# The state scan of a hybrid encoder: gram and by-token products of a chunk in one product per stationary operand

## The chip, the cores and the metric

The kernel runs on one core of one Trainium2 chip. The metric is the device time of one execution in microseconds (us). TensorE (PE) does the matrix products, VectorE (DVE) and ScalarE (ACT) the elementwise work and the copies out of PSUM, GpSimd (POOL) prepares arrays beside them, SyncE (SP) issues the DMAs.

## The reference

One encoder layer is applied to two sequences, 1024 and 256 tokens, with D_MODEL = 1024. It mixes tokens in two branches, a neighbourhood attention and an RWKV-7 scan, merges them with gates and ends with a squared-ReLU MLP. The change lies in the scan, which the reference states token by token, for two directions and eight heads of width 64:

```python
def step(S, inp):
    r_t, w_t, k_t, v_t, a_t, b_t = inp
    sa = jnp.einsum('zdhij,zdhj->zdhi', S, a_t)
    S = S * w_t[..., None, :] + sa[..., :, None] * b_t[..., None, :] + v_t[..., :, None] * k_t[..., None, :]
    y = jnp.einsum('zdhij,zdhj->zdhi', S, r_t)
    return S, y
```

Here `a` is minus the normalised key, `b` the normalised key times the learning rate, `k` the key, `r` the receptance, `w` the decay.

## The kernel before

The stages follow one another: input projections, attention, the scan (`scan_mixer`), gates and projections, MLP. In the scan, time is cut into chunks of C = 64 tokens. Two heads share the 128 partitions (64 rows each), so there are CT = 4 pairs of heads. Of each pair, NB = 5 blocks of BT = 256 tokens are worked through, in both directions at once (`u` = 0 and 1). A block `q` (20 of them) holds GR = 4 groups `g`, one chunk of each direction in each. The groups are taken two at a time: a half-step `t` (0 to 40) inverts the triangular systems of groups `ga`, `gb` and at the same time runs the state recurrence of the two groups before (`sa`, `sb_` of block `qs`) and makes the arrays of the two groups after (the same `sa`, `sb_` of block `qa`).

For a group the parts are these.

- **Gram products** (`gram_products`, L422): the keys `b` and `k`, each stationary, times `a` and `r` side by side, so 128 columns. Four products of attention type per direction and head go to the bank GRAM_BANK.
- **By-token products** (`by_token`, L435, L438, and L442 for the values `v` at their first use): the same keys again, stationary, times the identity (for `b` its negative), 64 columns each, into TOK_BANK. They turn the arrays so that tokens are rows.
- **Start** (`begin`, L953, L957, L961, then `turn`, L967) on VectorE: masks the first gram block and forms the matrix to be inverted and its transpose. **Mask** (L946) masks the three other gram blocks. **Token copy** (L794 values, L795) on ScalarE copies the by-token products.
- **Levels** 0 to 4: `level_q` (L465), then VectorE's `join` (L1058), then `level_xy` (L477, L481), then ScalarE's `level_copy` (L815, at level 4 L818). `flip` (L451) turns a block ahead of level 0, with ScalarE's `flip_copy` (L810).
- **State**: `state_in` (L494, L499), `p_copy` on ScalarE (L822), `solved` (L510), `u_copy` (L826), `state_out` (L520, L523), `outputs` (L532 to L539).

In some half-steps **norm pieces** run as well (`side`): products L545, L550 or L556 into TOK_BANK or GRAM_BANK, and for each a VectorE or ScalarE operation that must have read the bank before the next array product writes it (`taken`).

The order of the instructions on each engine is the order of the program: every engine has its own loop over `t`, written out by hand, and they meet in semaphores only. So what a wait holds up is all that stands behind it on that engine. On TensorE, one half-step reads: q0, state_in(sa), xy0, solved, side 0, lora, q1, state_out, outputs, xy1, gram(sa), state_in(sb_), q2, side 1, by_token(sa), solved, xy2, state_out, wait for the mask, side 2 and 5, q3, outputs, side 3, gram(sb_), xy3, q4, side 4, by_token(sb_), xy4, flips. GpSimd's `prepare` (L299 to L338) writes the arrays a, r, b, k of the next block, gated by `x1_ready`, which the transpose L967 raises.

Of the kernel before, what the change touches and what calls it, by code (L numbers as in the profile page):

```python
# [6 lines left out]
ACT = mybir.ActivationFunctionType  # L7
# [3 lines left out]
P = 128  # L11
# [10 lines left out]
CT = 4  # L22
# [39 lines left out]
CS_N = CS_I + 2 * C  # L62
# [65 lines left out]
def scan_mixer(nc, lora, params, cn_scan, w_proj, ident, ones, mean, by_heads, by_row, sT, ob, regions, wb, wb_raw):  # L128

    with ExitStack() as ctx:  # L130
# [3 lines left out]
        def sem(n):  # L134
# [5 lines left out]
        gmask = cs[:, CS_G:CS_G + 2 * 4 * C]  # L140
        first = cs[:, CS_F:CS_F + 2 * C].rearrange("p (u t) -> p u t", u=2)
        joins = cs[:, CS_L:CS_L + LEVELS * 2 * C].rearrange("p (l t) -> p l t", l=LEVELS)
        eye, neg_eye = cs[:, CS_I:CS_I + C], cs[:, CS_I + C:CS_I + 2 * C]
# [12 lines left out]
        AR = [sb(f"sc_ar{n}", [P, 4, 2, BT]) for n in range(2)]  # L156
# [30 lines left out]
        flips_out = ps[:, GRAM_BANK, 0:HALF * C].rearrange("p (g t) -> p g t", g=HALF)  # L187
        flip_out = [ps[:, GRAM_BANK, g % HALF * C:(g % HALF + 1) * C] for g in range(GR)]
        p_out, u_out = apart(P_BANK, 0), apart(P_BANK, C)
        o_out, s_out = units(P_BANK, 2 * C, C), units(U_BANK, 2 * C, C)  # L190
        gram_out, tok_out = units(GRAM_BANK, 0, 4 * C), units(TOK_BANK, 0, 3 * C)
# [7 lines left out]
        first_b = sem("first_b")  # L199
        gram, masked, ai_ready, y1_ready, tok_ps, tok_ready = (  # L200
            sem("gram"), sem("masked"), sem("ai"), sem("y1"), sem("tok_ps"), sem("tok"))
# [69 lines left out]

        def side_step(t):

            return divmod(t // 2 - 1 if t % 2 == 0 else t // 2, NB)
# [15 lines left out]
        def _(pool):  # L290
            own = Steps(pool, prep_own)

            def prepare(q):
                ct, i = divmod(q, NB)
                a, r, b, k = (AR[q % 2][:, n, :, :] for n in range(4))
# [5 lines left out]
                if q >= 2:  # L301
                    pool.wait_ge(tok_ps, (q - 1) * GR)
# [37 lines left out]
            def prepare_first():  # L340
                r, b, k = (AR[0][:, n, :, :] for n in (1, 2, 3))
# [57 lines left out]
        def _(pe):  # L399
# [13 lines left out]
            def gram_products(q, g):  # L413
                n = q * GR + g
# [3 lines left out]
                x = AR[q % 2]  # L418
                for u in range(2):
                    for m, lhs in enumerate((2, 3)):  # L420
                        for rows in heads:
                            last = nc.tensor.matmul(  # L422
                                gram_out[rows, u, m * 2 * C:(m + 1) * 2 * C], x[rows, lhs, u, chunk(u, g)],
                                x[rows, 0:2, u, chunk(u, g)], start=True, stop=True)
                last.then_inc(gram, 1)

            def by_token(q, g):
                ct, i = divmod(q, NB)
                n = q * GR + g
                if n:  # L430
                    pe.wait_ge(tok_ready, n)
                x = AR[q % 2]
                for u in range(2):
                    for rows in heads:
# [1943 lines left out]
```

## Time and profile before

| | |
|---|---|
| time, median of 3 runs | 2531.3 us (2530.77 to 2533.07) |
| the profiled execution's own time | 2532.67 us |
| its span | 2530.9 us |
| TensorE busy (matmul) | 2416.8 us, 95% |
| VectorE, ScalarE, GpSimd busy | 1150.4, 727.4, 792.7 us |
| mean granted TensorE clock | 0.986 |
| products L465, L481, L477 (levels) | 3200, 3200, 2560 records |

The time of the profiled execution is the span and 1.8 us around it. The scan lies between about 808 and 1443 us of the span, its regular part from 835 to 1437 us. A matmul in float32 leaves two records in the trace, so "x16" in a row is 8 products. The trace models the end of a matmul: records overlap, and the distance between two starts tells more than a duration.

### The profile page before, as it was taken

To read this page: it belongs to the slowest core of one execution; us is meant where nothing else is said; L and a number is where in the kernel's file an instruction comes from. 1 tells how busy PE (TensorE), PEld (TensorE's weight loads), DVE (VectorE), ACT (ScalarE), POOL (GpSimd) and SP (SyncE) were. 2 spreads that over 40 slices of the span, in tenths; PEclk is the share of its full clock that TensorE was granted. 3 is DMA by queue.
4 is the path that set the end of the run, shared out by engine and by line. 5 is a ranking of instruction groups with operands and counts; after the bars stand their busy time and mean duration, and the time that the engine had idled before them with its cause. 6 is when DMAs were issued, how large, how long until landed. Compare 5 with 4: busy or idle time off the path is not lost. (4 is left out here: it accounts for less than half of the span.)

```text
span 2530.9 us, 62972 instructions
## 1 busy us (share of the span) xinstructions
PE 2416.8 (95%) x27732; PEld 2031.2 (80%) x27732; DVE 1150.4 (45%) x2492; ACT 727.4 (29%) x1812; POOL 792.7 (31%) x623
## 2 busy tenths in 40 slices
PE   7999999999997899999999799999999999999997
PEld 6885688888886788887888678888888888888886
DVE  3107820001324566666766554564444444444445
ACT  5117721111112555546455442211100011100014
POOL 3222122222231334333343272043332243232234
PEclk9999999999998899999999999999999999999998
DMA  6201022121111000000000062211101111111114
GB/s 170 54 26 40 10 88 75 67 75 54 42 34 52 3 4 4 4 4 4 4 4 4 3 261 105 96 55 34 42 34 34 51 34 42 40 36 34 34 67 150
DMA packets 39870, 124.92 MB, mean 49 GB/s; under 512 B 11568, under 2 KB 11568, under 8 KB 38448
## 3 DMA queue, kind: packets, MB, share of 16 engines
q1 hardware_dynamic: 39600, 120.90, 14.1%
q8 instruction: 221, 3.62, 0.6%
q14 instruction: 49, 0.40, 0.1%
HBM read 96.24 MB, written 20.97 MB: 46 GB/s over the span
## 5 line engine op out<-in xcount | busy, mean ns | idle before, releaser
L2199 DVE TENSOR_TENSOR ff_f<-ff_f,ff_ps 128x512 f32<-128x512 f32 x300 | 205.8, 686 | 173.3 <-PE ff_ps L98 173.3
L2107 ACT ACTIVATE ff_rl<-ff_ps 128x512 f32<-128x512 f32 (+1 forms) x96 | 50.6, 527 | 748.0 <-PE ff_ps L98 748.0
L2230 DVE TENSOR_TENSOR ff_sq<-ff_rl 128x512 f32<-128x512 f32 (+1 forms) x96 | 124.4, 1296 | 265.3 <-ACT ff_rl L2107 264.8
L1058 DVE TENSOR_TENSOR sc_q<-sc_ps,sc_cs 128x128 f32<-128x128 f32 x400 | 99.2, 282 | 196.6 <-PE sc_ps L465 194.5
L1974 POOL TENSOR_TENSOR ff_wd0h<-ff_wdr,params 128x1024 fp32r<-128x1024 f32 x16 | 30.3, 1895 | 459.6 <-DMA ff_wdr<-in_w_down 344.0
L815 ACT ACTIVATE sc_xy<-sc_ps 128x256 f32<-128x256 f32 x320 | 116.7, 387 | 175.2 <-PE sc_ps L481 172.6
L481 PE MATMUL sc_ps<-sc_xy,sc_q 64*64 64x64 f32 x3200 | 151.1, 221 | 7.2 <-DVE sc_q L1058 6.2
L98 PE MATMUL ff_ps<-hh,ff_wu1h 128*128 128x512 f32 (+1 forms) x384 | 136.0, 354 | 0.0
L98 PE MATMUL ff_ps<-hl,ff_wu1h 128*128 128x512 f32 (+1 forms) x384 | 136.0, 354 | 0.0
L98 PE MATMUL ff_ps<-hh,ff_wu1l 128*128 128x512 f32 (+1 forms) x384 | 135.8, 354 | 0.0
L98 PE MATMUL ff_ps<-hh,ff_wu0l 128*128 128x512 f32 (+1 forms) x384 | 135.8, 354 | 0.0
L98 PE MATMUL ff_ps<-hh,ff_wu0h 128*128 128x512 f32 (+1 forms) x384 | 135.8, 354 | 0.0
L98 PE MATMUL ff_ps<-hl,ff_wu0h 128*128 128x512 f32 (+1 forms) x384 | 135.8, 354 | 0.0
L481 PEld LDWEIGHTS sc_ps<-sc_xy,sc_q 64*64 64x64 f32 x3200 | 127.8, 138 | 9.8 <-DVE sc_q L1058 7.0
L465 PEld LDWEIGHTS sc_ps<-sc_xy,sc_ai 64*64 64x64 f32 x3200 | 77.5, 134 | 62.1 <-issue 28.7
L477 PE MATMUL sc_ps<-sc_q,sc_xy 64*64 64x64 f32 x2560 | 119.9, 233 | 6.2 <-DVE sc_q L1058 3.8
L1787 DVE TENSOR_TENSOR gp_gm<-gp_sg,gp_ps 128x512 f32<-128x512 f32 (+1 forms) x24 | 14.4, 599 | 245.2 <-PE gp_ps L98 245.2
L98 PE MATMUL ff_ps<-ff_wd0h,ff_gh 128*128 128x512 f32 x320 | 124.7, 390 | 1.1 <-DVE ff_f L2201 1.1
L98 PE MATMUL ff_ps<-ff_wd0l,ff_gh 128*128 128x512 f32 x320 | 124.6, 389 | 0.0
L98 PE MATMUL ff_ps<-ff_wd1h,ff_gh 128*128 128x512 f32 x320 | 124.6, 389 | 0.0
L98 PE MATMUL ff_ps<-ff_wd1l,ff_gh 128*128 128x512 f32 x320 | 124.5, 389 | 0.0
L98 PE MATMUL ff_ps<-ff_wd0h,ff_gl 128*128 128x512 f32 x320 | 124.5, 389 | 0.0
(327 smaller groups left out, 6843.4 us busy)
## 6 DMA issues: line engine op xcount, KB each, us to landing
ff_wur<-in_w_up SPq DMA_DIRECT2D x32, 512.0 KB, 3.5
ff_wdr<-in_w_down SPq DMA_DIRECT2D x32, 512.0 KB, 4.3
gwr<-in_w_in SPq DMA_DIRECT2D x31, 512.0 KB, 3.5
gm_dram<-gp_gm SPq DMA_DIRECT2D x8, 1280.0 KB, 4.5
ff_m<-gm_dram SPq DMA_DIRECT2D x16, 640.0 KB, 8.1
fr_x<-in_x SPq DMA_DIRECT2D x10, 512.0 KB, 4.8
ff_xs<-in_x SPq DMA_DIRECT2D x10, 512.0 KB, 4.5
x_dram<-ff_xo SPq DMA_DIRECT2D x10, 512.0 KB, 2.9
```

The costliest lines, as they stand in the source:

```text
L98: mm = nc.tensor.matmul(out, stationary[a], moving[b], start=first and n == 0, stop=last and n == len(pairs) - 1)
L465: last = nc.tensor.matmul(q_out[g][across(rows, u), u, :], AI[g][rows, u, :], XY[g][rows, X_AT, u, :], start=True, stop=True)
L477: nc.tensor.matmul(x_out[g][rows, u, :], XY[g][at, Y_AT, u, :], Q1[g][at, u, :], start=True, stop=True)
L481: last = nc.tensor.matmul(y_out[g][rows, u, :], Q1[g][rows, u, :], XY[g][rows, Y_AT, u, :], start=True, stop=True)
L815: nc.scalar.activation(XY[g][:, :, :, :].rearrange("p n u t -> p n (u t)"), yx_out[g], ACT.Copy).then_inc(xy_ready, 1)
L1058: nc.vector.tensor_tensor(Q1[g][:, :, :], q_out[g], joins[:, l, :].rearrange("p (u t) -> p u t", u=2), ALU.mult).then_inc(q_ready, 1)
L1787: nc.vector.tensor_tensor(gm[c % 2][:, 0, t0:t0 + tn], sga[:, t0:t0 + tn], ps[:, u % 8, 0:tn], ALU.mult).then_inc(merged, 1)
L1974: nc.gpsimd.tensor_tensor(high, w_raw[m], zero_like(high, zero), ALU.add).then_inc(high_done, 1)
L2107: nc.scalar.activation(rl[v % 2][:, 0:tn], ps[:, b, 0:tn], ACT.Relu).then_inc(relu, 1)
L2199: nc.vector.tensor_tensor(own, own, ps[:, 4 + v % 4, :], ALU.add).then_inc(added, 1)
L2230: nc.vector.tensor_tensor(sq[v % 2][:, 0:tn], rl[v % 2][:, 0:tn], rl[v % 2][:, 0:tn], ALU.mult).then_inc(squared, 1)
```

## The change

The arrays a and r of a block of even number lie with an identity behind them, those of odd number with one in front, so `[a, r, I]` or `[I, a, r]` is one moving operand of 192 columns. `arrays_by_token` takes the place of `gram_products` and `by_token`: per key (`b`, then `k`), direction and head one product of 192 columns. The products of `b` go to GRAM_BANK, those of `k` to TOK_BANK, and each of the two halves raises its own semaphore (`gram`, `gram_k`).

With that go these edits.

- The sign of `b` by token is no longer turned with a negative identity: `u_copy` scales by -1, and the mask table has another sign in one block.
- VectorE's `begin` masks two gram blocks (256 elements a partition in place of 128) and `mask` the two others (256 in place of 384). `begin` waits for the half of `b` only.
- ScalarE's token copy waits for `mask` too, since both read the same two banks. It moves behind the two copies of level 2 (first group) and behind `flip_copy` (second group), before which it stood ahead of `u_copy` and of the copies of level 4.
- Array products of a group wait for the mask and the token copy of the group before.
- The flips write to a free part of U_BANK, and `state_in` of the first group waits for `flip_copy`.
- `side 1` moves ahead of the arrays of the first group. The wait for the first group's mask, which stood ahead of q3, moves: in a half-step without norm pieces it is at the arrays of the second group (after the outputs), in one with pieces ahead of side 2, which now follows the outputs too.
- The second group's arrays stand ahead of xy3 where there are no pieces, and between xy3 and q4 where there are (`pieces(t)`). In the latter VectorE's start of that group moves behind the joins of level 4.
- ScalarE fills the identity once at the scan's start.

```diff
+            def arrays_by_token(q, g):
+                ct, i = divmod(q, NB)
+                n, j = q * GR + g, q % 2
                 pe.wait_ge(arr_ready, q + 1)
                 if n:
                     pe.wait_ge(masked, n)
+                    pe.wait_ge(tok_ready, n)
+                for m, done in enumerate((gram, gram_k)):
+                    if m == 1 and first_use(i, g):
...
+                    for u in range(2):
                         for rows in heads:
                             last = nc.tensor.matmul(
+                                by_way[rows, u, m, :], BK[j][rows, m, u, chunk(u, g)],
+                                moving[j][rows, :, u, chunk(u, g)], start=True, stop=True)
+                    last.then_inc(done, 1)
...
                 if inner:
+                    pe.wait_ge(flipped, min(t + 1, PAIRS))
                     state_in(qs, sa)
...
                 if more:
-                    gram_products(qa, sa)
+                    arrays_by_token(qa, sa)
                 if inner:
                     state_in(qs, sb_)
                 if levels:
                     level_q(q, 2, ga)
                     level_q(q, 2, gb)
-                side(t, 1)
-                if more:
-                    by_token(qa, sa)
                 if inner:
                     solved(qs, sb_)
...
-                side(t, 3)
-                if more:
-                    gram_products(qa, sb_)
+                if more and not pieces(t):
+                    arrays_by_token(qa, sb_)
+                if more and pieces(t):
+                    pe.wait_ge(masked, qa * GR + sa + 1)
+                    pe.wait_ge(tok_ready, qa * GR + sa + 1)
+                side(t, 2)
+                side(t, 5)
                 if levels:
                     level_xy(q, 3, ga)
                     level_xy(q, 3, gb)
+                side(t, 3)
+                side(t, 4)
+                if more and pieces(t):
+                    arrays_by_token(qa, sb_)
                 if levels:
                     level_q(q, 4, ga)
                     level_q(q, 4, gb)
-                side(t, 4)
-                if more:
-                    by_token(qa, sb_)
...
-                    if l == 3 and more:
+                    if l == (4 if pieces(t) else 3) and more:
                         start_group(qa, sb_)
```

First place: TensorE in the middle of a half-step (t = 8). L422 are gram products, L494 and L499 state_in, L465 level_q of level 2, L435 and L438 by-token products, L510 solved, L477 the first of xy2. Before:

```order
L422 MATMUL sc_ps<-sc_ar_7714 64x128 x8
L494 MATMUL sc_ps<-sc_vt,sc_gm_7734 64x64 x4
L499 MATMUL sc_ps<-sc_s_7758,sc_ar_7713 64x64 x4
L465 MATMUL sc_ps<-sc_xy_7739,sc_ai_7741 64x64 x4
L465 MATMUL sc_ps<-sc_xy_7739,sc_ai_7742 64x64 x4
L435 MATMUL sc_ps<-sc_cs,sc_ar_7714 64x64 x2
L438 MATMUL sc_ps<-sc_cs,sc_ar_7714 64x64 x2
L435 MATMUL sc_ps<-sc_cs,sc_ar_7714 64x64 x2
L438 MATMUL sc_ps<-sc_cs,sc_ar_7714 64x64 x2
L510 MATMUL sc_ps<-sc_pt_7752,sc_xy_7740 64x64 x4
L477 MATMUL sc_ps<-sc_q_7745,sc_xy_7739 64x64 x4
```

The same place now (L448 are the products of 192 columns, L502 and L507 state_in, L473 level_q, L518 solved, L485 xy2):

```order
L448 MATMUL sc_ps<-sc_planes,sc_bk_7715 64x192 x8
L502 MATMUL sc_ps<-sc_vt,sc_gm_7735 64x64 x4
L507 MATMUL sc_ps<-sc_s_7759,sc_planes 64x64 x4
L473 MATMUL sc_ps<-sc_xy_7740,sc_ai_7742 64x64 x4
L473 MATMUL sc_ps<-sc_xy_7740,sc_ai_7743 64x64 x4
L518 MATMUL sc_ps<-sc_pt_7753,sc_xy_7741 64x64 x4
L485 MATMUL sc_ps<-sc_q_7746,sc_xy_7740 64x64 x4
```

The eight by-token products that stood between level_q and solved are gone from there; their columns are in the array products ahead of state_in.

Second place: TensorE at the end of a half-step without norm pieces (t = 9), from the second group's arrays to the flip L451. L442 are the by-token products of v, L481 with sc_q belongs to xy3 and xy4. Before:

```order
L422 MATMUL sc_ps<-sc_ar_7713 64x128 x8
L477 MATMUL sc_ps<-sc_q_7747,sc_xy_7740 64x64 x4
L481 MATMUL sc_ps<-sc_xy_7740,sc_q_7747 64x64 x4
L477 MATMUL sc_ps<-sc_q_7748,sc_xy_7740 64x64 x4
L481 MATMUL sc_ps<-sc_xy_7740,sc_q_7748 64x64 x4
L465 MATMUL sc_ps<-sc_xy_7740,sc_ai_7743 64x64 x4
L465 MATMUL sc_ps<-sc_xy_7740,sc_ai_7744 64x64 x4
L435 MATMUL sc_ps<-sc_cs,sc_ar_7713 64x64 x2
L438 MATMUL sc_ps<-sc_cs,sc_ar_7713 64x64 x2
L442 MATMUL sc_ps<-sc_cs,sT 64x64 x2
```

The same place now (L444 the products of v, L489 with sc_q of xy3 and xy4, L459 the flip):

```order
L448 MATMUL sc_ps<-sc_planes,sc_bk_7714 64x192 x4
L444 MATMUL sc_ps<-sc_cs,sT 64x64 x4
L448 MATMUL sc_ps<-sc_planes,sc_bk_7714 64x192 x4
L485 MATMUL sc_ps<-sc_q_7748,sc_xy_7741 64x64 x4
L489 MATMUL sc_ps<-sc_xy_7741,sc_q_7748 64x64 x4
L485 MATMUL sc_ps<-sc_q_7749,sc_xy_7741 64x64 x4
L489 MATMUL sc_ps<-sc_xy_7741,sc_q_7749 64x64 x4
L473 MATMUL sc_ps<-sc_xy_7741,sc_ai_7744 64x64 x4
L473 MATMUL sc_ps<-sc_xy_7741,sc_ai_7745 64x64 x4
L489 MATMUL sc_ps<-sc_xy_7741,sc_q_7748 64x64 x4
L489 MATMUL sc_ps<-sc_xy_7741,sc_q_7749 64x64 x4
L459 MATMUL sc_ps<-sc_cs,sc_xy_7740 64x64 x4
```

Between level_q of level 4 and xy4 nothing is left.

Third place: VectorE at the end of a half-step with norm pieces (t = 8). L1000 are the norm pieces, L985 and L1074 the state and the outputs, L953 to L967 the start of the second group, L1058 the joins of level 4, L946 the mask. Before:

```order
L1000 SCALAR_TENSOR_TENSOR sc_kk_7723<-sT,params,sc_ps 128x512
L985 SCALAR_TENSOR_TENSOR sc_s_7757<-sc_ps,sc_edge_7716,sc_kept 128x64 x2
L1074 TENSOR_TENSOR sc_y_7726<-sc_y_7726,sc_ps 128x2x64
L953 TENSOR_TENSOR sc_gm_7734<-sc_ps,sc_cs 128x2x64
L957 TENSOR_TENSOR sc_ai_7744<-sc_gm_7734,sc_cs 128x128
L961 TENSOR_TENSOR sc_xy_7740<-sc_ai_7744,sc_cs 128x128
L967 STREAM_TRANSPOSE sc_xy_7740<-sc_xy_7740 128x128
L1058 TENSOR_TENSOR sc_q_7745<-sc_ps,sc_cs 128x128
L1058 TENSOR_TENSOR sc_q_7746<-sc_ps,sc_cs 128x128
L946 TENSOR_TENSOR sc_gm_7734<-sc_ps,sc_cs 128x2x192
```

The same place now:

```order
L1008 SCALAR_TENSOR_TENSOR sc_kk_7724<-sT,params,sc_ps 128x512
L993 SCALAR_TENSOR_TENSOR sc_s_7758<-sc_ps,sc_edge_7717,sc_kept 128x64 x2
L1082 TENSOR_TENSOR sc_y_7727<-sc_y_7727,sc_ps 128x2x64
L1066 TENSOR_TENSOR sc_q_7746<-sc_ps,sc_cs 128x128
L1066 TENSOR_TENSOR sc_q_7747<-sc_ps,sc_cs 128x128
L962 TENSOR_TENSOR sc_gm_7735<-sc_ps,sc_cs 128x2x128
L965 TENSOR_TENSOR sc_ai_7745<-sc_gm_7735,sc_cs 128x128
L969 TENSOR_TENSOR sc_xy_7741<-sc_ai_7745,sc_cs 128x128
L975 STREAM_TRANSPOSE sc_xy_7741<-sc_xy_7741 128x128
L956 TENSOR_TENSOR sc_gm_7735<-sc_ps,sc_cs 128x2x128
```

The start of the second group (L962 to L975) has moved from ahead of the joins of level 4 to behind them.

## Rows read from the trace of the kernel before

**Rows 1.** Windows view, scan's regular part: PE, PEld, DVE, ACT, POOL busy us; granted clock.
```profile
835.00:1437.00 602.00, 560.59 (x17330) 489.70 (x17330) 369.39 (x1191) 323.35 (x1016) 207.59 (x255) 0.98 0.02 4
```

**Rows 2.** Timeline, TensorE, middle of t = 9: start, us, instruction, records.
```profile
969.16 0.45 PE L465 MATMUL sc_ps<-sc_xy,sc_ai 64*64 64x64 f32 x15
969.44 0.28 PE L435 MATMUL sc_ps<-sc_cs,sc_ar 64*64 64x64 f32 x4
...
970.04 0.27 PE L510 MATMUL sc_ps<-sc_pt,sc_xy 64*64 64x64 f32 x2
...
970.21 0.33 PE L477 MATMUL sc_ps<-sc_q,sc_xy 64*64 64x64 f32 x7
```

**Rows 3.** Timeline, TensorE, end of t = 9.
```profile
971.53 0.28 PE L523 MATMUL sc_ps<-sc_ut,sc_tk 64*64 64x64 f32 x4
...
972.74 0.93 PE L422 MATMUL sc_ps<-sc_ar 64*64 64x128 f32 x14
...
974.61 0.69 PE L465 MATMUL sc_ps<-sc_xy,sc_ai 64*64 64x64 f32 x16
...
975.83 0.63 PE L481 MATMUL sc_ps<-sc_xy,sc_q 64*64 64x64 f32 x16
976.27 0.61 PE L451 MATMUL sc_ps<-sc_cs,sc_xy 64*64 64x64 f32 x8
...
977.31 0.34 PE L494 MATMUL sc_ps<-sc_vt,sc_gm 64*64 64x64 f32 x8
```

**Rows 4.** Timeline, ScalarE, t = 9.
```profile
969.46 0.28 ACT L822 ACTIVATE sc_pt<-sc_ps 128x128 f32<-128x128 f32 x1 [0.76 <-PE sc_ps L499]
...
976.22 0.38 ACT L795 ACTIVATE sc_tk<-sc_ps 128x256 f32<-128x256 f32 x1
976.48 0.45 ACT L818 ACTIVATE sc_xy<-sc_ps 128x128 f32<-128x128 f32 x2
```

**Rows 5.** Timeline, VectorE, t = 9.
```profile
969.57 0.49 DVE L1058 TENSOR_TENSOR sc_q<-sc_ps,sc_cs 128x128 f32<-128x128 f32 x2 [1.33 <-PE sc_ps L465]
...
974.81 0.31 DVE L967 STREAM_TRANSPOSE sc_xy<-sc_xy 128x128 f32<-128x128 f32 x1
975.04 0.62 DVE L1058 TENSOR_TENSOR sc_q<-sc_ps,sc_cs 128x128 f32<-128x128 f32 x2
```

**Rows 6.** Timeline, TensorE, t = 12: the solve, with the idle time before it.
```profile
1013.07 0.34 PE L510 MATMUL sc_ps<-sc_pt,sc_xy 64*64 64x64 f32 x8 [0.54 <-ACT sc_pt L822]
```

**Rows 7.** Timeline, TensorE and VectorE, t = 11 (norm product in an odd half-step).
```profile
998.61 0.28 PE L523 MATMUL sc_ps<-sc_ut,sc_tk 64*64 64x64 f32 x4
998.70 2.90 DVE L933 TENSOR_SCALAR sc_icl<-sc_icl 128x512 f32<-128x512 f32 x1
...
1005.62 0.34 PE L494 MATMUL sc_ps<-sc_vt,sc_gm 64*64 64x64 f32 x8
```

**Rows 8.** Timeline, TensorE, t = 8 (norm pieces), end of state_out to next state_in.
```profile
955.07 0.28 PE L523 MATMUL sc_ps<-sc_ut,sc_tk 64*64 64x64 f32 x4
955.70 1.20 PE L556 MATMUL sc_ps<-sc_n,cn 2*128 2x256 f32 x4 [0.35 <-DVE sc_gm L946]
...
963.70 0.34 PE L494 MATMUL sc_ps<-sc_vt,sc_gm 64*64 64x64 f32 x8
```

**Rows 9.** Groups of VectorE's instructions, 835 to 1437 us: busy us, mean ns.
```profile
L946 DVE TENSOR_TENSOR sc_gm<-sc_ps,sc_cs 128x384 f32<-128x384 f32 x78 | 41.5, 532 | 0.0
...
L957 DVE TENSOR_TENSOR sc_ai<-sc_gm,sc_cs 128x128 f32<-128x128 f32 x78 | 27.1, 348 | 2.7
...
L953 DVE TENSOR_TENSOR sc_gm<-sc_ps,sc_cs 128x128 f32<-128x128 f32 x78 | 22.2, 285 | 12.6 <-PE sc_ps L422 12.5
```

**Rows 10.** Timeline, TensorE, start of the scan.
```profile
827.98 1.97 PE L422 MATMUL sc_ps<-sc_ar 64*64 64x128 f32 x16 [0.63 <-DVE sc_gm L946]
```

**Rows 11.** Timeline, GpSimd and VectorE, t = 8.
```profile
960.30 1.27 POOL L306 TENSOR_TENSOR sc_ar<-sc_fac,sT 128x512 f32<-128x512 f32 x1
...
960.40 1.31 DVE L961 TENSOR_TENSOR sc_xy<-sc_ai,sc_cs 128x128 f32<-128x128 f32 x1
```

More of the change, by code:

```diff
@@ L61 @@
 CS_I = CS_L + LEVELS * 2 * C
[L62 removed]
+CS_N = CS_I + C
 E_B0, E_G0 = 12, 27
@@ L270, in nth, with pieces @@
             return ((q * 2 + g // HALF) * LEVELS + l) * HALF + g % HALF + 1
+        def pieces(t):
+            if t < 1:
+                return False
+            ct, i = side_step(t)
+            if t % 2:
+                return (i == 0 and ct + 1 < CT) or (i == 1 and ct > 0)
+            return ct + 1 < CT if i == 3 else ct > 0
         def side_step(t):
@@ L294, in prepare @@
                 ct, i = divmod(q, NB)
-                a, r, b, k = (AR[q % 2][:, n, :, :] for n in range(4))
+                a, r, b, k = AR[q % 2]
                 raw_r, raw_k = sT[:, ct, :], sT[:, ct + CT, :]
@@ L417, in gram_products @@
                     pe.wait_ge(masked, n)
-                x = AR[q % 2]
-                for u in range(2):
-                    for m, lhs in enumerate((2, 3)):
+                    pe.wait_ge(tok_ready, n)
+                for m, done in enumerate((gram, gram_k)):
+                    if m == 1 and first_use(i, g):
+                        for u in range(2):
+                            for rows in heads:
+                                nc.tensor.matmul(v_out[rows, u, :], sT[rows, ct + 2 * CT, tokens(i, u, g)],
+                                                 eye[rows, :], start=True, stop=True)
+                    for u in range(2):
@@ L421, in gram_products @@
                         for rows in heads:
                             last = nc.tensor.matmul(
[L423 to L434, printed above, removed]
-                        nc.tensor.matmul(tok_out[rows, u, 0:C], x[rows, 2, u, chunk(u, g)],
-                                         neg_eye[rows, :], start=True, stop=True)
-                    for rows in heads:
-                        last = nc.tensor.matmul(tok_out[rows, u, C:2 * C], x[rows, 3, u, chunk(u, g)],
-                                                eye[rows, :], start=True, stop=True)
-                    if first_use(i, g):
-                        for rows in heads:
-                            last = nc.tensor.matmul(tok_out[rows, u, 2 * C:3 * C],
-                                                    sT[rows, ct + 2 * CT, tokens(i, u, g)],
-                                                    eye[rows, :], start=True, stop=True)
-                last.then_inc(tok_ps, 1)
@@ L882, in _ @@
                     level_copy(q, 2, gb)
+                if more:
+                    token_copy(qa, sa)
                 if late:
@@ L905, in _ @@
                     flip_copy(qa, sa // HALF)
+                if more:
+                    token_copy(qa, sb_)
             def high_half(ct):
```

86 lines of the change are left out of this document (45 added, 41 removed).

## The prediction

> **What bounds the kernel now.** I read the page first: TensorE is busy for 95% of the span, so a change is worth what it adds to TensorE's row of products or takes from it, and no more. Then the stage that changes, in the view by windows: in the regular part of the scan TensorE's records cover 560.6 of 602 us at a granted clock of 0.98, while VectorE, ScalarE and GpSimd are busy for 369, 323 and 208 us [rows 1]. So 41 us at most are seen as idle there, and the other engines matter only through waits at single places. Last the timeline, half-step by half-step, since the mean hides where those places are. In it the reader is to look at distances between starts. A set of 16 by-token records takes 0.47 us (four records every 0.117 us: 969.44 to 970.04 is 0.60, with v's records in between [rows 2]), a set of 16 gram records of 128 columns takes 0.77 to 0.85 us (972.74, 14 of the 16 in 0.67 from first to last start [rows 3]). The latencies around TensorE are longer than such a set: ScalarE's copy L822 begins 0.30 us after the last product that feeds it and takes 0.28 us [rows 2, 4], and VectorE's joins begin 0.41 us after level_q and take 0.49 us for the two groups [rows 2, 5]. TensorE stays busy only because other products stand in those places. By-token products are two of these fillers.
>
> **The change, part by part.** I cut a half-step in two: from the first state_in to the end of the second state_out (point S), and from S to the next state_in.
>
> *A, the products.* Columns before: 16 records of 128 and 16 of 64. Now: 16 of 192. The columns are the same. From 29.2 ns (64 columns) and 53.3 ns (128) between records [rows 2, 3] the line through both has 5 ns a record that do not go with columns, so 16 records fewer save 0.08 us; with TensorE's columns at full clock as the slope it is 0.04. I take 0.06. In the first stretch that is 39 x 0.06 = -2.3 us; in the second it is in the numbers of C and D. The trace has no product of 192 columns; the bounds are 0 (a record costs its columns only) and -0.08 x 80 = -6.4 us.
>
> *B, ahead of the solve.* Now: state_in, level_q of level 2, then solved at once. In t = 9 level_q begins at 969.16 with the last record of state_in; the solve's operand is copied by 969.46 + 0.28 = 969.74, and TensorE could begin about 0.05 later, 0.63 after 969.16. Level_q ends 0.28 after (969.44). So TensorE stands for 0.35 us where before the by-token set filled it. The copy cannot come sooner, as it follows the products of state_in. There are 39 such places. In six of them (t = 2, 12, 14, 22, 24, 34) the solve already waits 0.5 to 0.8 us for that copy, since ScalarE does other work (t = 12: 0.54 [rows 6]); the longer arrays ahead of it leave that end where it is, so I count 33: 33 x 0.35 = +11.5 us. Bounds: 0 if the joins behind it had been as late anyway (they end about 0.9 after level_q begins, but the first group's is ready at 0.70 and xy2 starts at 1.05 today [rows 2, 5], so only little of it), and 39 x 0.47 = +18.
>
> *C, from S on, no norm pieces (18 half-steps after t = 0).* Now: q3 0.28, outputs 0.70, arrays 1.28 (1.51 with v), xy3 0.75, a wait of 0.3 for the level copy as today (974.3 to 974.61 [rows 3]), q4, then nothing before xy4. Its join for the second group is ready about 0.75 after that group's level_q, which starts 0.35 after the first; xy4 takes 0.25 more, so 1.3. Then flips, with ScalarE's copies directly behind xy4 (the 0.38 us of L795 no longer stand ahead of L818 [rows 4]): flip copy done and state_in 0.85 after xy4. Sum 5.5, with v 5.7. Before: from S = 971.65 (971.53 + 0.12) to 977.31 is 5.66 in t = 9 [rows 3]. The same distance at the other 17: with v 5.55 to 5.99 (two with stalls of their own, 5.94 and 6.94); without v 5.3 to 5.45 where no mask is waited for, 5.75 to 6.4 where it is, twice 7.9 behind a VectorE instruction as long as that of [rows 7]. The wait for the mask costs 0.5 us (955.19 to 955.70 [rows 8]) and goes, since outputs and q3, 0.98 us, now stand ahead of it: it is the one clear gain here, in 7 of these. So 7 x +0.1, 4 x +0.15, and 7 x about -0.3: -1 us.
>
> *D, from S on, with pieces (20).* Here the start of the second group is behind the joins of level 4 and on the path, since the flip of that group needs its transpose. From the start of q4: joins 0.41 to 0.82; the longer mask 0.40 (128 elements 0.285, 384 elements 0.532 [rows 7], so 256 about 0.40; all [rows 9]), two further steps of 0.35, transpose 0.31 [rows 5]: 2.25; flip, its copy and state_in 0.75 more: 3.0. Before it: q3 and outputs 0.98, sides 1.0 to 1.5, xy3 0.75, wait for the pieces' VectorE work 0.3, arrays 1.28 or 1.51. Sums against today:
> t = 12, 22, 32: 8.0 against 7.55; t = 14, 24, 34: 7.8 against 7.36; t = 20, 30: 8.0 against 7.8; t = 13, 23, 33: 7.45 against 6.75; t = 11, 21 (and 1): VectorE is held until 1001.6 by L933, xy3 waits for it as today, and the arrays of 1.5 us and the chain of 3.0 come after it: 8.5 against 6.9 (998.73 to 1005.62 [rows 7]); t = 36: 7.5 against 7.24; t = 16, 26: 7.9 against 8.54; t = 8, 18, 28: 7.9 against 8.5 (8.51 from 955.19 to 963.70 [rows 8]; it loses a 1.3 us stall that VectorE has there behind GpSimd).
> 3 x 0.45 + 3 x 0.45 + 2 x 0.2 + 3 x 0.7 + 3 x 1.5 + 0.3 - 2 x 0.6 - 3 x 0.6 = +7 us. Bounds: -6 (the chain costs nothing new, and the mask waits go) and 20 x 1.2 = +24.
>
> *E, the scan's start.* The second and third user of the banks wait for a token copy behind the mask, 0.5 us each, at the place of the wait of 0.63 us [rows 10]; t = 0 has few fillers: +1.5 us together. The fill of the identity (one ScalarE instruction of 512 elements) lies beside VectorE's scans and costs nothing. GpSimd's edits change no duration.
>
> **Sum.** -2.3 + 11.5 - 1 + 7 + 1.5 = +16.7 us. The profiled execution took 2532.67 us, so 2549.4; it stands 1.4 us above the median of the runs, which makes 2548.0.
>
> In the Trainium skill, "TensorE: Matmul & The Clock Gate", "Back-to-back issue gap", a product in a stream is spaced by its weight load as well as by its columns, which speaks for fewer, wider products. By its figures (about 81 ns at 128 columns, 131 at 512) I estimate 8 ns for 64 more columns and some 70 ns for each record dropped, a gain of about 1 us a group. Here records of 64 columns start every 29 ns, so the trace does not agree.
>
> **The rivals.**
> *R1, slower still.* The chain of D falls into GpSimd's work. In t = 8 L961, 0.29 us elsewhere, takes 1.31 us and ends with GpSimd's L306 [rows 11]. Two of the chain's steps have both operands in SBUF, and they now stand where nothing covers them. At +1 us in each of 20 half-steps, less where it happens already: +18, so 2566. It decides from one GpSimd array operation per piece half-step in that place. Against it: those operations are mostly gated by the same transposes, so GpSimd often stands then. The Trainium skill, "SBUF — State Buffer", "SBUF: two separate sides", calls this port a lock that one of the two engines holds for the whole instruction; the row agrees.
> *R2, faster.* The stalls that I add are swallowed by later waits that exist anyway (41 us are idle), while the mask waits (16 x 0.5 = -8), the token copies ahead of level 4 (20 x 0.2 = -4) and the merge (-5) are true gains: with +1.5 at the start -15.5, so 2516. It decides if the joins, not the solve, hold xy2, and if q4 is late by its own chain. Against it: in t = 9 and t = 19 no idle time at all is shown, so there is no wait to swallow anything.
> *R3, the loads count.* If the by-token columns ride for free on a stationary operand that is loaded anyway, 0.47 us a group go: -37 us on the sum, 2511. The equal slope in A speaks against it.
> *R4, nothing.* D comes out at its lower bound and B at half: within 5 us of 2531.
>
> **How the numbers follow.** Forecast (2538 to 2562) 0.50; R1 0.18; R2 0.12; R3 0.07; R4 0.13. Below 0.2% (5 us), about what measuring this kernel can tell, is R4 and the near end of others. Slower 0.72, same 0.10, faster 0.18. The range has to hold R4 and R1: 2528 to 2571.
>
> **What would show it.** In the profile after: products of 192 columns with starts 77 to 82 ns apart; an idle time before the solve, released by ScalarE's copy, in most half-steps; xy4 waiting for the join of level 4; in half-steps with pieces a gap between the two flips, released by the transpose, of about 1 us; no wait for the mask ahead of q3. The forecast is wrong if the regular part of the scan is not some 15 us longer than 602, or if the solve comes without a gap.

## The result: slower by 0.7%, and the profile after

The changed kernel takes 2549.16 us (median of 4 runs, 2544.94 to 2556.1), the kernel before 2532.19 us beside it (4 runs, 2530.77 to 2535.46). The ratio is 1.0073 with a 95% interval of 1.0059 to 1.0088: slower by 15 to 22 us. The profiled execution of the changed kernel took 2556.1 us, the longest of its four; its span is 2554.3 us.

The head of the page of the changed kernel (busy us, share of the span, instructions):

```profile
span 2554.3 us, 60499 instructions
PE 2419.7 (95%) x26452; PEld 2017.9 (79%) x26452; DVE 1145.9 (45%) x2492; ACT 737.0 (29%) x1813; POOL 792.3 (31%) x623
```

TensorE issues 1280 records fewer and is as long at work as before (2416.8 us). So neither were products saved nor are they dearer; the time must be in gaps. Two windows that mean the same in both kernels, from the first state_in of the scan to the last (us, then busy us of PE, PEld, DVE, ACT, POOL; granted clock). Before:

```profile
850.00:1433.00 583.00, 545.27 (x16958) 476.55 (x16955) 361.90 (x1166) 312.65 (x989) 197.93 (x242) 0.99 0.02 4
```

After:

```profile
853.50:1455.20 601.70, 545.24 (x15734) 463.76 (x15730) 361.36 (x1166) 321.66 (x991) 197.36 (x242) 0.98 0.01 4
```

Of the 23.4 us by which the span grew, 18.7 are here, 3.5 ahead of this window (the scan's start) and 1.2 behind it. TensorE's busy time in it is the same to 0.03 us, and its idle time grew from 37.7 to 56.5 us. These rows answer to [rows 1]. The waits of TensorE in the changed kernel between 835 and 1437 us (waiting line, releaser: us in total, times, longest):

```profile
PE sc_ps L459 <- DVE sc_xy L975: 18.0, 20, 1.2
PE sc_ps L489 <- DVE sc_q L1066: 11.0, 24, 2.6
PE sc_ps L518 <- ACT sc_pt L829: 9.9, 38, 0.8
PE sc_ps L485 <- DVE sc_q L1066: 6.7, 6, 1.5
```

and the kernel before:

```profile
PE sc_ps L481 <- DVE sc_q L1058: 6.2, 6, 2.3
PE sc_ps L510 <- ACT sc_pt L822: 4.9, 8, 0.8
...
PE sc_ps L465 <- DVE sc_gm L946: 3.1, 8, 0.8
```

The first is the flip behind the transpose of the second group, once in each of the 20 half-steps with pieces; before there was no such wait. The third is the solve behind ScalarE's copy, in 38 places where it had been 8. The wait for the mask ahead of q3 is gone. The lines that answer to [rows 2], TensorE in the middle of t = 6 of the changed kernel (start, us, instruction, records; the half-steps without a stall of their own read alike):

```profile
927.97 1.31 PE L448 MATMUL sc_ps<-sc_planes,sc_bk 64*64 64x192 f32 x14
...
929.11 0.33 PE L448 MATMUL sc_ps<-sc_planes,sc_bk 64*64 64x192 f32 x2
...
929.45 0.22 PE L473 MATMUL sc_ps<-sc_xy,sc_ai 64*64 64x64 f32 x1
929.46 0.45 PE L473 MATMUL sc_ps<-sc_xy,sc_ai 64*64 64x64 f32 x15
930.08 0.34 PE L518 MATMUL sc_ps<-sc_pt,sc_xy 64*64 64x64 f32 x8 [0.18 <-ACT sc_pt L829]
```

From the first pair of 192-column records to the eighth it is 1.14 us, seven distances, so a pair takes 0.163 us and a record 81.4 ns. And level_q of level 2 starts at 929.45, the solve at 930.08: 0.63 us, of which level_q fills 0.28. The row shows only 0.18 as idle, since the modelled ends of the last products reach into the gap; the distance between starts is what counts.

### The profile page after: what moved, and what is told of

Its sections match the earlier page's. It is cut to its first block and busy times, and to the rows that moved or that the text cites. A ratio compares the mean times of both kernels' runs of the same rounds, so it can differ in the third digit from the quotient of the medians.

```text
span 2554.3 us, 60499 instructions
## 1 busy us (share of the span) xinstructions
PE 2419.7 (95%) x26452; PEld 2017.9 (79%) x26452; DVE 1145.9 (45%) x2492; ACT 737.0 (29%) x1813; POOL 792.3 (31%) x623
## 5 line engine op out<-in xcount | busy, mean ns | idle before, releaser
L2238 DVE TENSOR_TENSOR ff_sq<-ff_rl 128x512 f32<-128x512 f32 (+1 forms) x96 | 118.1, 1230 | 273.9 <-ACT ff_rl L2115 273.4
L489 PE MATMUL sc_ps<-sc_xy,sc_q 64*64 64x64 f32 x3200 | 154.4, 223 | 12.0 <-DVE sc_q L1066 11.0
L489 PEld LDWEIGHTS sc_ps<-sc_xy,sc_q 64*64 64x64 f32 x3200 | 130.1, 138 | 18.2 <-DVE sc_q L1066 17.4
L448 PE MATMUL sc_ps<-sc_planes,sc_bk 64*64 64x192 f32 x1280 | 130.4, 332 | 10.9 <-POOL sc_edge L375 7.3
L485 PE MATMUL sc_ps<-sc_q,sc_xy 64*64 64x64 f32 x2560 | 116.9, 234 | 8.1 <-DVE sc_q L1066 6.7
```

Of the source, the lines that this page charges most:

```text
L448: last = nc.tensor.matmul(by_way[rows, u, m, :], BK[j][rows, m, u, chunk(u, g)], moving[j][rows, :, u, chunk(u, g)], start=True, stop=True)
L485: nc.tensor.matmul(x_out[g][rows, u, :], XY[g][at, Y_AT, u, :], Q1[g][at, u, :], start=True, stop=True)
L489: last = nc.tensor.matmul(y_out[g][rows, u, :], Q1[g][rows, u, :], XY[g][rows, Y_AT, u, :], start=True, stop=True)
L2238: nc.vector.tensor_tensor(sq[v % 2][:, 0:tn], rl[v % 2][:, 0:tn], rl[v % 2][:, 0:tn], ALU.mult).then_inc(squared, 1)
```

## The experiments

I name distances between marks of TensorE's row as the prediction does: the first stretch is from the first state_in to S (end of the second state_out, taken 0.06 us behind the start of its last record), the second from S to the next state_in. Sums are over half-steps t = 1 to 38, worked out from the timelines of the profiled executions. The table gives every run; "scan" is the distance between the first and the last state_in of the profiled execution. It holds what that one execution lost to a lower clock there (windows times the share not granted: 13.7 us in the changed kernel, 6.8 in the one before, 1.7 to 8.5 in the others), so the medians decide, not the scan.

| kernel | median us | before on the same chip | ratio (95%) | scan us |
|---|---|---|---|---|
| before | 2532.2 | | | 582.9 |
| changed | 2549.2 | 2532.2 | 1.0073 (1.0059 to 1.0088) | 601.7 |
| x1_fill | 2542.3 | 2531.9 | 1.0038 (1.0025 to 1.0051) | 586.1 |
| x2_start | 2546.9 | 2531.9 | 1.0066 (1.0048 to 1.0083) | 595.0 |
| x3_both | 2534.6 | 2531.9 | 1.0009 (1.0000 to 1.0018) | 580.8 |
| x10_after_half | 2544.6 | 2529.8 | 1.0059 (1.0042 to 1.0076) | 591.6 |
| x9_both_half | 2526.4 | 2530.1 | 0.9982 (0.9972 to 0.9991) | 572.2 |
| x4_acttok | 2532.8 | 2531.9 | 1.0003 (0.9993 to 1.0013) | 581.2 |
| x6_acttok_mask | 2516.7 | 2530.1 | 0.9945 (0.9928 to 0.9963) | 564.1 |
| x11_place | 2546.6 | 2529.8 | 1.0070 (1.0055 to 1.0085) | 592.4 |
| x7_half | 2530.0 | 2530.1 | 1.0000 (0.9990 to 1.0009) | 576.3 |
| x8_half_acttok_mask | 2509.7 | 2530.1 | 0.9919 (0.9904 to 0.9934) | 557.9 |

**Step B: a filler ahead of the solve.** From the changed kernel, the first group's arrays go between level_q of level 2 and the solve:

```diff
-                if more:
-                    arrays_by_token(qa, sa)
                 if inner:
                     state_in(qs, sb_)
                 if levels:
                     level_q(q, 2, ga)
                     level_q(q, 2, gb)
+                if more:
+                    arrays_by_token(qa, sa)
                 if inner:
                     solved(qs, sb_)
```

> The changed kernel, with the first group's products of 192 columns between level_q of level 2 and the solve, where the by-token products stood, in place of ahead of state_in. Theory (the solve's operand is never ready at once, and something must stand before it): the 0.35 us stall before the solve goes in 39 half-steps, 33 of them really, so about -11 us against the changed kernel, some 2538 us; the stretch from the arrays' place to xy2 falls by 0.35 to 0.4 us. Rival (the longer half-step comes from the columns of the products themselves or from chains on the other engines): nothing moves, 2549, or it gets slower since the first group's start comes later on VectorE.

Measured: 2542.3, 6.8 us less than the changed kernel. The wait falls from 9.9 us in 38 places to:

```profile
PE sc_ps L518 <- ACT sc_pt L829: 2.5, 7, 0.5
```

So the stall ahead of the solve is caused by the missing filler and is worth some 7 us, less than the 11 I expected. In the profiled executions the 38 half-steps differ by 16.3 us, but some 7 of those are what the changed kernel's lost more to the clock (13.7 us against 6.9; below).

**Step D: the start of the second group ahead of the joins of level 4.** From the changed kernel:

```diff
-                    if l == (4 if pieces(t) else 3) and more:
+                    if l == 3 and more:
                         start_group(qa, sb_)
```

> The changed kernel, with VectorE's start of the second group ahead of the joins of level 4 in the half-steps with norm pieces too. Theory (in those half-steps the chain mask, two steps, transpose stands behind the joins and holds the second flip): the distance from the flips to state_in falls from 1.91 to about 1.05 us in 20 half-steps while xy4 comes up to 0.3 later, so -10 to -17 us, 2532 to 2539. Rival (the chain only moves the stall to the joins of level 4): within 5 us of the changed kernel.

Measured: 2546.9, only 2.2 us less; the expectation missed, and its rival (the chain only moves the stall to the joins) came. The wait of the flip (18.0 us) is gone, and another stands in its place. TensorE's waits in this kernel:

```profile
PE sc_ps L489 <- DVE sc_q L1066: 23.6, 24, 2.6
PE sc_ps L518 <- ACT sc_pt L829: 9.9, 38, 0.8
```

From flip to state_in the 20 half-steps are 17.4 us shorter, from q4 to flip 12.4 us longer. The arrays stand directly ahead of q4, so VectorE's start of the group (some 1.3 us of work) and its joins become ready together. Whichever goes first, the other is late: xy4 behind the joins, or the flip behind the start. The order on VectorE decides only which of them waits. I take what is at fault to be that TensorE has nothing between q4 and xy4: in the kernel before, with a filler there, the start stood ahead of the joins too, and waits for a join at this product were 6.2 us in 6 places.

**Both.**

> Both edits of the two runs before. If the two stalls are separate their gains add: -21 to -28 us against the changed kernel, 2521 to 2528, so faster than before the change. If one only uncovers the other, the sum is well under that of the parts.

Measured: 2534.6, 14.6 us less than the changed kernel, where the two parts gave 6.8 and 2.2. The waits are those of the two parts (23.4 us for the joins, 2.9 for the solve). Together they give 5 us more than apart. The intervals, some 4 us to each side for every one of these runs, allow that this is nothing, and no row explains it; it stays open. The expectation (21 to 28 us) was missed as in x2_start: it took D at its full wait.

**What the changed kernel's new orders are worth without the new product.** From the kernel before, only ScalarE's token copies move, as the change moves them:

```diff
-                if more:
-                    token_copy(qa, sa)
                 if inner:
                     u_copy(qs, sb_)
                 if levels:
                     level_copy(q, 2, ga)
                     level_copy(q, 2, gb)
+                if more:
+                    token_copy(qa, sa)
...
-                if more:
-                    token_copy(qa, sb_)
                 if levels:
                     level_copy(q, 4, ga)
                     level_copy(q, 4, gb)
                 if t + 1 < PAIRS:
                     flip_copy(qa, sa // HALF)
+                if more:
+                    token_copy(qa, sb_)
```

> The kernel before, with only ScalarE's order changed as in the change: the first group's token copy behind u_copy and the level 2 copies, the second's behind the copies of level 4 and the flip copy. Theory (found in the trace after: the stretch from xy2 to the end of state_out is 0.2 us shorter with v, as u_copy no longer stands behind the token copy, and level 0 no longer waits for the level 4 copies): 7 us less from the first and 4 from the second, 2520 us. Rival (the shorter stretch comes from the products' place, not from ScalarE's order): no change, 2532; or slower, since by-token products now wait for a later token copy.

Measured: no change (2520 was expected). Of the two effects the trace shows both: 5.0 us less from xy2 to S and 3.4 less from flip to state_in, and 8.0 more from S to xy3, as TensorE waits ahead of q3 for a token copy that now comes late. The next kernel takes the wait away from there, as the change does:

```diff
+                if levels:
+                    level_q(q, 3, ga)
+                    level_q(q, 3, gb)
-                if more:
+                if more and pieces(t):
                     pe.wait_ge(masked, qa * GR + sa + 1)
                 side(t, 2)
-                if more:
+                if more and pieces(t):
                     pe.wait_ge(tok_ready, qa * GR + sa + 1)
                 side(t, 5)
-                if levels:
-                    level_q(q, 3, ga)
-                    level_q(q, 3, gb)
```

> The kernel before, with ScalarE's order of the changed kernel and with the wait for the first group's mask and token copy as there: none ahead of q3 without norm pieces, behind q3 with them. Theory (the shorter stretch behind xy2, -5 us, was real in the run with ScalarE's order alone and was lost again, +8, at the token-copy wait ahead of q3): now the loss is gone and the mask wait too, so the changed order without the changed products gives -8 to -12 us, 2520 to 2524. Rival (TensorE pays the same wait at the second group's gram products or at the norm pieces): within 4 us of 2532.

Measured: 2516.7, ratio 0.9945: 13.3 us faster than before, a little more than expected. The 38 half-steps are 18.8 us shorter: 5.0 from xy2 to S, 4.9 from S to xy3, the rest in the other pieces (this profiled execution entered the scan 2.4 us later, which takes some of it back, and lost 3.4 us less to the clock). The waits of this kernel:

```profile
PE sc_ps L490 <- DVE sc_q L1067: 5.1, 7, 2.2
PE sc_ps L486 <- DVE sc_q L1067: 4.9, 3, 1.9
PE sc_ps L519 <- ACT sc_pt L831: 4.9, 8, 0.8
```

No wait for the mask is left, and the solve waits in 8 places as before. So the change contains a gain of 13 us, in edits that have nothing to do with the width of a product. The mask's wait was not moved without the copies, so what it gives alone is not shown.

**The place alone.** From x6_acttok_mask, with separate products as before, by_token goes directly behind gram_products in both groups (sides 1 and 4, which stood ahead of it, move with it):

```diff
+                side(t, 1)
                 if more:
                     gram_products(qa, sa)
+                    by_token(qa, sa)
                 if inner:
                     state_in(qs, sb_)
                 if levels:
                     level_q(q, 2, ga)
                     level_q(q, 2, gb)
-                side(t, 1)
-                if more:
-                    by_token(qa, sa)
...
+                side(t, 4)
                 if more:
                     gram_products(qa, sb_)
+                    by_token(qa, sb_)
...
                     level_q(q, 4, ga)
                     level_q(q, 4, gb)
-                side(t, 4)
-                if more:
-                    by_token(qa, sb_)
```

> The kernel before with ScalarE's token copies and the mask wait moved (2516.7 us) and, in addition, the separate by-token products of 64 columns directly behind the gram products of their group, so that they stand neither ahead of the solve nor ahead of xy4. Gram and by-token products stay separate, with their own loads of the stationary operand. Theory (the place costs, not the form of the product: 16 records of 192 columns take 1.30 us, 16 of 128 and 16 of 64 took 1.32): 0.35 us at 33 to 39 solves and 0.3 at most level 4 products come back, +17 to +25 us on 2516.7, 2534 to 2542. Rival (the wide product itself is what costs, for its later first half or its two banks): the time stays near 2517.

Measured: 2546.6, ratio 1.0070: against the kernel before 30 us worse than x6_acttok_mask, and in total the same as the changed kernel. This is the run that settles the main matter: without one product of 192 columns, a loss as large is there. It does not lie in the same places: over the 38 half-steps the second stretches are 6.2 us longer than in the kernel before where the changed kernel's are 13.1, since here the second group's products stand ahead of xy3 in every half-step and VectorE's start of that group stays ahead of the joins. So the place costs what the change costs, and that the totals agree is in part chance. Its wait ahead of the solve is the changed kernel's:

```profile
PE sc_ps L519 <- ACT sc_pt L829: 9.7, 38, 0.8
```

and its timeline behind q4 of t = 9 shows what the place ahead of xy4 was:

```profile
979.24 0.69 PE L474 MATMUL sc_ps<-sc_xy,sc_ai 64*64 64x64 f32 x16
...
980.00 0.80 PE L490 MATMUL sc_ps<-sc_xy,sc_q 64*64 64x64 f32 x16
...
980.90 0.30 PE L460 MATMUL sc_ps<-sc_cs,sc_xy 64*64 64x64 f32 x3
```

From q4 to the flip it is 1.66 us. In x6_acttok_mask, the same stretch, with v's set too (24 records) in it:

```profile
971.40 0.69 PE L474 MATMUL sc_ps<-sc_xy,sc_ai 64*64 64x64 f32 x16
971.92 0.28 PE L444 MATMUL sc_ps<-sc_cs,sc_ar 64*64 64x64 f32 x4
...
972.62 0.63 PE L490 MATMUL sc_ps<-sc_xy,sc_q 64*64 64x64 f32 x16
973.07 0.46 PE L460 MATMUL sc_ps<-sc_cs,sc_xy 64*64 64x64 f32 x8
```

1.67 us. The by-token products cost nothing there: with them or without, the flip comes 1.66 us after q4. No row of x11_place shows an idle time in this place, as xy4's records spread out (0.90 us from its start to the flip, where it is 0.45) while the second join is awaited. My range of 17 to 25 us was too low for this reason: I had counted idle times that rows show. Counted by starts, t = 5, which has no set of v, pays 0.56 us ahead of the second state_in (5.08 to 5.64) and gets back 0.12 up to xy2 (1.20 to 1.08); it pays 0.57 from S to xy3 (1.71 to 2.28) and gets back 0.10 from there to q4 (1.20 to 1.10). A half-step with v (t = 19) pays 0.80 in each place (5.08 to 5.88, 1.71 to 2.51) and gets back 0.35 and 0.10. Over the 38 half-steps the two places that got the sets are 28.1 and 27.6 us longer, and all others together 26.6 shorter.

**VectorE's half ahead of the start of a group.** In [rows 7] the decay's L933 takes 2.90 us. GpSimd's work begins when VectorE's transpose L967 releases it. From the kernel before:

```diff
+                    if l == 2 and ahead:
+                        half(q + 2, 1)
                     if l == 2 and more:
                         start_group(qa, sa)
                         mask(qa, sa)
-                    if l == 2 and ahead:
-                        half(q + 2, 1)
```

> The kernel before, with VectorE's L933 (the learning rate, 512 elements) ahead of the start of the first group instead of behind its mask, so that it doesn't meet GpSimd's long operations, which begin when that start ends. Theory (VectorE's 2.9 us in t = 11, 17, 21, 27, 31 and 37 is a wait for GpSimd): L933 takes 0.4 us in all half-steps and the stalls of 1.0 to 2.3 us at the level products there go, while the start of the first group comes 0.4 us later in the odd half-steps: -4 to -8 us, 2524 to 2528. Rival (the operation is slow for a reason of its own, or GpSimd's wait moves to the next VectorE operation): no change.

Measured: no change (ratio 1.0000), so this one missed. The instruction does get fast. Its group in the kernel before and in x7_half (busy us, mean ns):

```profile
L933 DVE TENSOR_SCALAR sc_icl<-sc_icl 128x512 f32<-128x512 f32 x19 | 20.1, 1060 | 0.0
```

```profile
L933 DVE TENSOR_SCALAR sc_icl<-sc_icl 128x512 f32<-128x512 f32 x19 | 7.9, 417 | 0.0
```

But the mask now comes 0.3 to 0.5 us later in the odd half-steps, which have L933, and TensorE waits for it ahead of q3: 7.8 us in 16 places where the kernel before had 3.1 in 8, and 0.69 us in t = 17 where it had 0.35:

```profile
PE sc_ps L465 <- DVE sc_gm L946: 7.8, 16, 0.8
```

```profile
1092.37 0.46 PE L465 MATMUL sc_ps<-sc_xy,sc_ai 64*64 64x64 f32 x16 [0.69 <-DVE sc_gm L946]
```

If that took the gain, there must be one where this wait is gone: in x6_acttok_mask and in the kernels with the change. Three runs tried it.

> The kernel before with all three edits of order: ScalarE's token copies, the mask wait, and L933 ahead of the start. If the gains are separate: -12 to -18 us against the kernel before, 2514 to 2520, a version that beats both. If each only uncovers the next wait, it is no better than the better of the two.

Measured: 2509.7, ratio 0.9919, 7 us less than x6_acttok_mask, and below the 2514 to 2520 expected. Over the 38 half-steps it is 6.7 us shorter, and S to xy3 alone 7.4. It is the fastest of all, 20.4 us ahead of the kernel before and some 39 ahead of the changed one.

> The kernel of both edits (products between level_q 2 and the solve, early start of the second group), with VectorE's L933 ahead of the start of the first group too. Theory on the clock (the half-speed stretches of some 9 us in t = 18 and t = 28 follow the stalls of 1.4 and 0.9 us of t = 17 and t = 27): without those stalls no such stretch shows at t = 18 and 28, and the time falls by 6 to 10 us to about 2526. Rival (the clock falls there for another reason): the stretches stay and only the 2 to 5 us of the stalls go.

Measured: 2526.4, 8.2 us less than x3_both, as expected; but its profiled execution lost only 1.7 us less to the clock in the scan than that of x3_both (1.7 against 3.4), so this doesn't bear out that the clock was the cause. With a filler back ahead of the solve and this order on VectorE, the 192-column form is at last faster than the kernel before, by 0.2%, but 17 us behind x8_half_acttok_mask, which has the old products.

> The changed kernel with VectorE's L933 ahead of the start of the first group. Theory on the clock (long stalls of t = 17 and t = 27 bring the half-speed stretches behind them, 9 us each in the profile of the changed kernel): the stalls of 1.4 us go, the stretches at t = 18 and t = 28 go with them, -6 to -12 us against 2549, about 2540. Rival: only the stalls' own 3 to 5 us or nothing, as in the kernel before, where the same edit alone gave nothing in the time.

Measured: 2544.6, 4.6 us less than the changed kernel. The theory's 6 to 12 missed; it is the rival's 3 to 5, the stalls alone. The low clock behind them could give little back in the median: the changed kernel's profiled execution was granted a mean clock of 0.982, its three others 0.985 to 0.987, and those of x10_after_half 0.986 to 0.987.

## Why the prediction was right, and where it was not

The forecast of 2548.0 is 1.2 us from the median, and its main reason (by-token products are fillers, and what they hid comes to light) is what x11_place shows. That the sum came so close is luck, as its terms did not: C has the wrong sign, A is a little too large a gain, and a gain nearly as large as B is missing altogether; they nearly cancel. Of the profiled execution's 23.4 us of span, 6.4 are in the first stretches, 13.1 in the second ones, 3.5 ahead of them. In the first stretches t = 18, 19 and 28, where the clock was low, are 9.8 us longer; so the others are 3.4 us shorter than before, where A and B had forecast 9.2 more. About 7 us of the span are not in the median.

**A, the products: a little mis-sized.** I took -2.3 us from 53.3 ns a record of 128 columns, which my rows do not give. The last two of the 16 records of [rows 3] start at 973.51:

```profile
973.51 0.28 PE L422 MATMUL sc_ps<-sc_ar 64*64 64x128 f32 x2
```

So seven distances between pairs take 0.77 us from 972.74 on, 0.110 a pair and 54.8 ns a record, and the 16 take 0.88 us. With the 0.47 of the by-token set that is 1.34; sixteen records of 192 columns take 16 x 81.4 ns = 1.30. The saving is 0.04 us a group, 1.6 us in the first stretch. The records start in pairs, so each of these figures is the mean of two. The Trainium skill, "TensorE: Matmul & The Clock Gate", "Wait — 56ns, not 53.3ns?", puts a product among others like it at its columns at full clock and 2.5 ns more. Taken for one record, I estimate from it 29.2, 55.8 and 82.5 ns for 64, 128 and 192 columns, which the rows (29.2, 54.8, 81.4) meet within 1.1 ns, and 0.04 us for 16 records dropped, as they show. No columns came free with a stationary operand that was loaded anyway (R3).

**B, ahead of the solve: right.** Level_q to solve is 0.63 us in the rows above, as worked out from the copy's latency, in every half-step but t = 3 (0.67) and the six that I had named, where xy2 comes as long after the arrays as before. From the start of the first group's arrays to xy2 the half-steps (without the three of slow clock) are 9.7 us longer, where A and B together made 9.2. What hangs on it in the time is less: x1_fill brings back 6.8.

**Missed: u_copy.** In t = 9 of the kernel before, ScalarE's copies behind the second solve read:

```profile
970.36 0.28 ACT L794 ACTIVATE sc_vt<-sc_ps 128x128 f32<-128x128 f32 x1 [0.15 <-PE sc_ps L442]
970.53 0.38 ACT L795 ACTIVATE sc_tk<-sc_ps 128x256 f32<-128x256 f32 x1
970.79 0.28 ACT L826 ACTIVATE sc_ut<-sc_ps 128x128 f32<-128x128 f32 x1
```

After:

```profile
973.55 0.28 ACT L829 ACTIVATE sc_pt<-sc_ps 128x128 f32<-128x128 f32 x1 [1.42 <-PE sc_ps L507]
973.72 0.57 ACT L811 ACTIVATE sc_kept<-sc_s,sc_edge 128x64 f32<-128x64 f32 x2
974.29 0.28 ACT L833 ACTIVATE sc_ut<-sc_ps 128x128 f32<-128x128 f32 x1
```

The token copies of 0.17 and 0.26 us no longer stand ahead of u_copy, which state_out waits for. I counted this move for the flips alone and not for the first stretch. From xy2 to S the changed kernel is 9.7 us shorter; x4_acttok shows 5.0 of it for this move alone, and the rest comes with the place of the products (9.6 in x11_place, 5.0 in x6_acttok_mask).

**C, from S on without pieces: wrong.** I forecast -1 us, and it is +4.8 over the 18 half-steps. Most take 5.80 us against my 5.5, with v 6.2 against 5.7. I take the reason to be that each piece of my sum stood at the spacing of starts that it had in the kernel before, where the set behind it begins while its last records end, and that these seams come dearer (x11_place pays 0.56 us for a set that I had at 0.47); no run shows this for each piece. The wait for the mask is gone as forecast.

**D, from S on with pieces: right.** +7 forecast, +8.3 measured over the 20 half-steps, and within half a microsecond for these kinds (t = 12, 22, 32: 8.0 us forecast, 8.04 to 8.17 measured; 14, 24, 34: 7.8, 7.80; 20, 30: 8.0, 8.35; 13, 23, 33: 7.45, 7.78; 11, 21: 8.5, 8.99; 16, 26: 7.9, 7.44; 8, 18, 28: 7.9, 7.68 to 7.80); t = 1, put with 11 and 21, took 7.78. The chain that I had worked out stands in the timelines of VectorE and then TensorE at the end of t = 16 of the changed kernel:

```profile
1087.51 0.49 DVE L1066 TENSOR_TENSOR sc_q<-sc_ps,sc_cs 128x128 f32<-128x128 f32 x2 [0.77 <-PE sc_ps L473]
1087.91 0.42 DVE L962 TENSOR_TENSOR sc_gm<-sc_ps,sc_cs 128x256 f32<-128x256 f32 x1
1088.36 0.29 DVE L965 TENSOR_TENSOR sc_ai<-sc_gm,sc_cs 128x128 f32<-128x128 f32 x1
1088.69 0.29 DVE L969 TENSOR_TENSOR sc_xy<-sc_ai,sc_cs 128x128 f32<-128x128 f32 x1
1089.02 0.31 DVE L975 STREAM_TRANSPOSE sc_xy<-sc_xy 128x128 f32<-128x128 f32 x1
```

```profile
1089.38 0.33 PE L459 MATMUL sc_ps<-sc_cs,sc_xy 64*64 64x64 f32 x3 [0.85 <-DVE sc_xy L975]
1090.09 0.34 PE L502 MATMUL sc_ps<-sc_vt,sc_gm 64*64 64x64 f32 x8
```

The longer first mask takes 0.42 us where I had put 0.40, and the flip waits 0.85. What I did not see is that undoing D gives almost nothing (2.2 us), since the joins take over the wait (x2_start).

**E, the start: near.** The first state_in is at 853.51 instead of 850.02, +3.5 against 1.5. But the first array product already starts 1.6 us later (825.68, before 824.09), and that place varies from 823.2 to 826.3 between the profiled executions of these kernels. From there to the first state_in it is 27.83 us instead of 25.93: +1.9.

**The rivals.** R1 (the chain falls into GpSimd's work) did not come: the wait of the flip is 0.85 us in 17 places and about 1.2 in t = 8, 18 and 28 alone. R2 was half true: the gains at the mask and at the copies exist (x6_acttok_mask, -13 us), but the stalls are not swallowed. R3 fell with the 1.30 us of A, R4 with the interval.

## What to carry to other kernels

Before products are merged, look at what they stand between: a product that fills the time while another engine turns a result around costs little or nothing, and the merged one is paid at its new place (here 0.56 us a set, of which 0.1 came back, and 16 records less saved 0.04). A wait taken off an in-order engine is worth what it held up, and an edit can be worth nothing alone and 7 to 13 us where another has freed the place in which its gain was lost (x4_acttok with the mask's wait moved: 13 for both; x7_half on top of these: 7 more). Here the order on the helping engine did not cure a filler that was taken away (x2_start, 2.2 us); putting one back did (x1_fill, 6.8).

## What the runs showed of the hardware that I had not expected

TensorE's granted clock halved in the middle of work. Windows of the changed kernel (the clock is the third number from the end):

```profile
1104.00:1108.00 4.00, 2.98 (x89) 2.77 (x93) 2.99 (x9) 1.50 (x6) 0.00 (x0) 0.77 0.02 6
1108.00:1112.00 4.00, 4.00 (x53) 2.38 (x52) 0.96 (x3) 1.14 (x5) 0.77 (x1) 0.50 0.01 4
1112.00:1116.00 4.00, 4.00 (x70) 3.56 (x68) 0.88 (x4) 1.29 (x3) 0.00 (x0) 0.50 0.00 0
1116.00:1120.00 4.00, 3.82 (x136) 3.46 (x133) 2.42 (x9) 2.24 (x8) 0.00 (x0) 0.95 0.01 4
```

For 8 us and a part of the window ahead the clock is at 1.2 GHz, with TensorE busy throughout. The same happens from 1268 to 1276 us. Ahead of both TensorE stood still for over 1 us in the half-step before (t = 17 and 27). It costs this execution about 7 us more than the kernel before lost to the clock in the scan (13.7 against 6.8, the sum of 5 us windows times what was not granted), which is as much as it stands above its own median. In x10_after_half and x9_both_half those stalls are shorter and the clock holds there. Of the kernels with stalls of over 1 us in both t = 17 and t = 27, x1_fill and x2_start have such a stretch behind t = 27 (1251 to 1262, 1259 to 1269 us) and none behind t = 17, x3_both has one behind t = 17 (1097 to 1104) and none behind t = 27. So it came behind some of these stalls and not behind others; whether they cause it stays open.

A VectorE instruction with both ends in SBUF, L933, takes 2.90 us in five places of the kernel before and 0.42 us everywhere when it stands ahead of the transpose that releases GpSimd. GpSimd's instruction in t = 11 of the kernel before:

```profile
998.41 2.91 POOL L359 TENSOR_TENSOR sc_kds<-sT,sc_kds 128x1280 f32<-128x1280 f32 x1 [6.87 <-DVE sc_xy L967]
```

It ends at 1001.32 and L933, started at 998.70, at 1001.60, 0.28 us later: it looks held until the other is done, not slowed all along. The mean of 417 ns in x7_half shows what the instruction itself takes. The Trainium skill, "SBUF — State Buffer", "SBUF: two separate sides", says that of a GpSimd instruction and a VectorE instruction in a two-port mode or with two SBUF inputs, whichever starts first gets the shared port for its whole length. Both rows agree, if L933 is of such a kind, which no row shows.
